# A two-block network on one core: where the state space tables and the bias table are computed

## The chip, the core and the metric

One NeuronCore of a Trainium2 chip runs the whole program in one launch. The metric is the device time of one execution in microseconds (us): the median of three executions was 3872.09 us. The program is written by hand for five engines, each with its own instruction stream: TensorE (PE in the profile, PEld for its weight loads), VectorE (DVE), ScalarE (ACT), GpSimd (POOL) and SyncE (SP), which here only issues transfers. Engines meet at semaphores alone.

## The reference, cut to what matters

```python
def s5_mixer(u, lam_re, lam_im, log_step, b_re, b_im, c_re, c_im, d, glu_w, glu_b):
    lr = jnp.minimum(lam_re, -1e-4)
    li = lam_im
    step = jnp.exp(log_step)[:, None]
    mag = jnp.exp(lr * step)
    ang = li * step
    abr = mag * jnp.cos(ang)
    abi = mag * jnp.sin(ang)
    nr = abr - 1.0
    den = lr * lr + li * li
    cr = ((nr * lr + abi * li) / den)[..., None]
    ci = ((abi * lr - nr * li) / den)[..., None]
    bbr = cr * b_re - ci * b_im
    bbi = cr * b_im + ci * b_re
    # s[t] = a * s[t-1] + bb * u[t], complex, for 32 groups of 64 states
    ...
    y = einsum(sr, c_re) - einsum(si, c_im) + d * u
...
x = first_block(...)    # rmsnorm, x @ w_in -> u and v, s5_mixer(u), pool_mixer(v), w_out, MLP
return second_block(x)  # band attention with bias = rel_table[:, clip(rel) + 128], GLA, gates
```

The state space part takes its coefficients a, Bbar and C from small arrays of 32 x 64 values. The attention of the second block adds a bias that depends on the distance between query and key only.

## The kernel before, in words

The program is a row of stages, each a block of five instruction streams (`c.stage`), and an engine enters the next stage only when all have ended the one before. The change touches the first two, which `build` calls; the third uses what they make.

**Input projection** (`input_projection`). 17 tiles of 128 tokens (the first holds 16 meta tokens) are multiplied by w_in, 1024 x 1024. Values are split in a high part, rounded on ScalarE, and a low part, made on DVE, and each product is three matmuls (lines 120 to 122). First the eight blocks of w_in are loaded by SP into a staging ring of two (line 239; block k waits until DVE has split block k-2), split by ScalarE (line 284) and DVE (line 316). SP's order is written out: cols, the first two x tiles, then the blocks with the third x tile (`fetch(2)`) after block k = 2, then `rel`, then the other x tiles (line 231). The ring of x has NX = 3 buffers; a fetch into a used one waits for ScalarE's square of its old tile (line 270) and TensorE's transposes (line 134). `turn(n)` transposes a tile on TensorE, ScalarE takes the high part (line 276), DVE the low part (line 143). ScalarE and DVE do turn(0) after block k = 2. Per tile, ScalarE then evicts u (line 302), and DVE evicts v (line 345), which is transposed again and written to vT (line 356).

POOL has little here: it makes the identity, and it waits for `ext`, the negated bias table laid out flat by two DVE operations (lines 326 and 328), writes it to memory (line 256) and spreads it to 8 x 128 rows of 768 values, `skew` (line 258, 3 MB). The attention reads skew much later. Last it copies the meta tokens' u to `u_meta` (line 262), which the tables' stage reads.

**Tables** (`ssm_tables`). 2048 states lie as 128 partitions x NQ = 16. The stage makes, in this order on DVE: the small chain (lr, angle, magnitude, sine and cosine with ScalarE's Exp and Sin, the coefficients cr and ci), operations on 128x16 values; Bbar (`bb`), from B; the powers V = C a^j, j to 8, a `complex_product` of six operations on 128x256 each; the powers W = Bbar a^j, seven more; and K plus d's diagonal. Every DVE operation waits for the one before (`ready`). TensorE multiplies Bbar with V to K (lines 636 and 638) when V is made, ScalarE evicts K (line 530) in eight parts; TensorE transposes W, and ScalarE evicts it to E (line 536). SP loads B, C and d (line 464), then um8 in 16 small loads (line 468), and when K is made copies it in eight shifted pieces into M (line 474), which POOL has cleared (line 495). SP ends the stage when um8 and M are there.

POOL builds the phase table T (`Tc`, `Ts`, 258 columns for each of the 16): from sine and cosine it squares three times, and then doubles the table, each doubling a complex product (lines 489 and 493). It starts when Bbar is made (`small_made`). Of the largest doubling, 64 to 128 columns more, POOL makes half and DVE, after K, the other half:

```python
e.wait_ge(*T_half(1))
n, m = NCH // 2 // TW * TW, 2 * TW
for lo in range(TW + 1, m, H):
```

**State space run** (`ssm_run`), the third stage: 16 steps q; TensorE turns u and multiplies by E, DVE multiplies with T and scans twice (line 738), POOL multiplies with T again, TensorE multiplies by M and V.

Of the kernel before, what the change touches and what calls it, by code (L numbers as in the profile page):

```python
# [154 lines left out]
def build(nc, t):  # L155
    ctx = ExitStack()
    with ctx:
# [26 lines left out]
def input_projection(c, u_grp, vT):  # L184
    t, bank, ident = c.t, c.bank, c.ident
    NX = 3
    tiles = [-1] + list(range(NT))
    n_all = len(tiles)
    with ExitStack() as st:
# [11 lines left out]
        n_rel = 2 * CLIP + 1  # L201
        flat_n = EXT - n_rel
        rel = c.sb(st, "rel", [NHEAD, n_rel])
        ext = c.sb(st, "ext_sb", [NHEAD, EXT])
        ext_d = c.scratch("ext", [NHEAD, EXT])
        c.skew = c.scratch("skew", [NHEAD, P, EXT])
        xv = by_time(t["x"][0])

        cols_in, rel_in = c.loads(2)
        w_in, x_in = c.loads(2), c.loads(NX)  # L210
        um_st, ext_st, skew_st = c.loads(3, "pool")
        ident_made, = c.events("pool", 1)
        squared, w_high, x_high, root, u_out = c.events("act", 5)
        meta_zero, w_low, x_low, mean_sq, rstd, v_out, vT_out, ext_made = c.events("dve", 8)
# [6 lines left out]
        def sync(e):  # L221
# [21 lines left out]
            e.dma_start(rel[:, :], t["rel_bias_2"][0]).then_inc(*rel_in.up())  # L243
# [3 lines left out]
            e.wait_ge(*skew_st(1))  # L247

        def gpsimd(e):
# [8 lines left out]
            e.dma_start(c.skew[:, :, :], bass.AP(  # L258
                tensor=ext_d[:, :].tensor, offset=0,
                ap=[[EXT, NHEAD], [0, P], [1, EXT]])).then_inc(*skew_st.up())  # L260
            e.wait_ge(*u_out(1))
            e.dma_start(c.u_meta[:, :], um[0:META, :]).then_inc(*um_st.up())

        def scalar(e):
# [39 lines left out]
        def vector(e):  # L304
# [7 lines left out]

            e.memset(xr[:, 0, :], 0.0).then_inc(*meta_zero.up())
            for k in range(KT):
# [6 lines left out]
            def last(step, n):  # L321
                return bass.AP(tensor=rel[:, :].tensor, offset=rel[:, :].offset + n_rel - 1,
                               ap=[list(rel[:, :].ap[0]), [step, n]])

            e.wait_ge(*rel_in(1))
            e.tensor_scalar(ext[:, 0:flat_n], last(0, flat_n), -1.0, None, ALU.mult,
                            ALU.bypass).then_inc(*ext_made.up())
            e.tensor_scalar(ext[:, flat_n:EXT], last(-1, n_rel), -1.0, None, ALU.mult,
                            ALU.bypass).then_inc(*ext_made.up())
# [73 lines left out]
def ssm(c, right, u_grp):  # L403
    with ExitStack() as st:
        tab = dict(
# [3 lines left out]
            Tc=c.sb(st, "Tc", [P, NQ, NCH]), Ts=c.sb(st, "Ts", [P, NQ, NCH]),  # L409
            rho=c.sb(st, "rho", [P, NQ]),  # L410
            um8=c.sb(st, "um8", [P, MCH, G]))
        ssm_tables(c, tab)
        g_tok = c.sb(right, "g_tok", [P, 2, CH, W5], F32, "right")
# [4 lines left out]
def ssm_tables(c, tab):  # L418
    t, bank, ident = c.t, c.bank, c.ident
    TW = 64  # L420
    with ExitStack() as st:
        W = [c.sb(st, f"W{x}", [P, NQ, CH, H]) for x in "ri"]
        tmp = c.sb(st, "tab_tmp", [P, 4, NQ * H])
        T_tmp = c.sb(st, "T_tmp", [P, 4, NQ * TW])
# [3 lines left out]
        sm = c.sb(st, "tab_small", [P, 24, NQ])  # L428
        d_sb = c.sb(st, "d_sb", [H, G])
        dd = c.sb(st, "d_diag", [H, G, H])  # L430
        (step, mag, ang, c1, sn, ar, ai, nai, nr, den, cr, ci, t1, t2, t3, t4, rd, r1, r2, kq, lr,
         wr, wi, _) = (sm[:, i, :] for i in range(24))
        Vr, Vi = (tab[k][:, :, :].rearrange("p q (j h) -> p q j h", h=H) for k in ("Vr", "Vi"))
        Tc, Ts = tab["Tc"], tab["Ts"]
        li = c.col("li", 0, NQ)

        def tmps(n, buf):
            return [buf[:, i, 0:NQ * n].rearrange("p (q n) -> p q n", q=NQ) for i in range(4)]

        t16, small = tmps(H, tmp), tmps(1, T_tmp)  # L440
        squares = [x[:, :, 0] for x in small]

        b_in, um8_in, m_in = c.loads(3)
        m_zero, pool_step, T_half = c.events("pool", 3)
        stepped, mags, sines, k_out, e_out = c.events("act", 5)
        dve_step, decay, angle, small_made, v_made, w_made, k_made = c.events("dve", 7)
        k_mm, w_turned = c.events("pe", 2)

        def complex_product(tt, outr, outi, xr, xi, yr, yi, tmps_, done=None):
            p1, p2, p3, p4 = tmps_  # L450
            tt(p1, xr, yr, ALU.mult)
            tt(p2, xi, yi, ALU.mult)
            tt(p3, xr, yi, ALU.mult)
            tt(p4, xi, yr, ALU.mult)
            tt(outr, p1, p2, ALU.subtract)
            if done is None:
                tt(outi, p3, p4, ALU.add)
            else:
                tt(outi, p3, p4, ALU.add, done)

        def sync(e):
            for out, src in ((B[0][:, :, :], "B_re"), (B[1][:, :, :], "B_im"),
# [14 lines left out]
            e.wait_ge(*m_in(CH))  # L477

        def gpsimd(e):
            before = None  # L480

            def made(ins, done=pool_step):
                nonlocal before
                ins.then_inc(*done.up())
                before = done(done.n)

            def tt(o, x, y, op, done=pool_step):
                e.wait_ge(*before)
                made(e.tensor_tensor(o, x, y, op), done)

            def put(fn, *args):
                e.wait_ge(*before)
                made(fn(*args))

            e.memset(tab["M"][:, :, :], 0.0).then_inc(*m_zero.up())
            before = small_made(1)
            complex_product(tt, wr, wi, c1, sn, c1, sn, squares)
            complex_product(tt, wr, wi, wr, wi, wr, wi, squares)
            complex_product(tt, wr, wi, wr, wi, wr, wi, squares)
            put(e.memset, Tc[:, :, 0], 1.0)  # L500
            put(e.memset, Ts[:, :, 0], 0.0)
            put(e.tensor_copy, Tc[:, :, 1], wr)
            put(e.tensor_copy, Ts[:, :, 1], wi)
            n = 2
            while n < NCH:
                h = n // 2
                m = min(n, NCH - n)
                complex_product(tt, Tc[:, :, n], Ts[:, :, n], Tc[:, :, h], Ts[:, :, h],
                                Tc[:, :, h], Ts[:, :, h], squares, T_half if m > TW else None)
                for lo in range(1, min(m, TW + 1), TW):  # L510
                    hi = min(lo + TW, m)
                    complex_product(tt, Tc[:, :, n + lo:n + hi], Ts[:, :, n + lo:n + hi],
                                    Tc[:, :, lo:hi], Ts[:, :, lo:hi], spread(Tc[:, :, n], hi - lo),
                                    spread(Ts[:, :, n], hi - lo), tmps(hi - lo, T_tmp))
                n *= 2

        def scalar(e):
            e.activation(step, c.col("log_step", 0, NQ), ACT.Exp).then_inc(*stepped.up())
            e.wait_ge(*decay(1))
            e.activation(mag, t1, ACT.Exp).then_inc(*mags.up())  # L520
            e.activation(tab["rho"][:, :], t1, ACT.Exp, scale=float(CH)).then_inc(*mags.up())
            for i, out in enumerate((sn, c1)):
                e.wait_ge(*angle(i + 1))
                e.activation(out, r1, ACT.Sin).then_inc(*sines.up())
# [14 lines left out]
        def vector(e):  # L539
# [19 lines left out]
            def stt(o, x, k, y, op1, op2):  # L559
                ready()  # L560
                made(e.scalar_tensor_tensor(o, x, k, y, op1, op2))

            def angle_in_range(shift):
                ts(kq, ang, shift, 1 / (2 * math.pi), ALU.add, ALU.mult)
                ts(kq, kq, ROUND, None, ALU.add, ALU.bypass)
                ts(kq, kq, ROUND, None, ALU.subtract, ALU.bypass)
                stt(r1, kq, -TWO_PI_HI, ang, ALU.mult, ALU.add)
                stt(r1, kq, -TWO_PI_LO, r1, ALU.mult, ALU.add)
                ts(r1, r1, shift, None, ALU.add, ALU.bypass)
                ts(r1, r1, PI_LOW, -PI_LOW, ALU.min, ALU.max, angle)  # L570

# [2099 lines left out]
```

## Time and profile before

| | |
|---|---|
| three executions | 3870.68, 3872.09, 3889.64 us; median 3872.09 |
| the profiled execution, its own time | 3886.32 us |
| its span | 3884.6 us |
| mean clock granted to TensorE | 0.947 of full speed |
| TensorE busy | 3508.8 us (90%) |
| DVE, ScalarE, POOL busy | 1766.7 (45%), 1096.6 (28%), 499.0 us (13%) |

The profile is one execution, recorded instruction by instruction; its time is 14.2 us over the median of the three executions without it. "L345" is line 345 of the kernel; "a<-b" reads "writes tile a from tile b"; in brackets stands how long the engine was idle before the instruction and what ended that. A line such as 143 or 489 belongs to a helper that many places use, so tiles tell them apart. The granted clock is given as a share of 2.4 GHz; it is 1.0 or 0.5 (1.2 GHz) at any moment, and values in between are means.

### The profile page before, as it was taken

Reading aid. Unit: us, or ns where it says so; the run is one execution under the profiler, and the core shown is the slowest. Engines: PE = TensorE matmul, PEld = TensorE weight load, DVE = VectorE, ACT = ScalarE, POOL = GpSimd, SP = SyncE. Lnnn points to the kernel's source line nnn. Section 1 sums busy time; section 2 is a strip of 40 time slices with the busy share of each in tenths; the row PEclk is TensorE's granted clock in tenths of the full one; section 3 lists DMA queues with packets and bytes.
Section 4 is the critical chain, followed back from the end, with each engine's and each line's share of the span. In section 5 each row is a group of like instructions: output and inputs, shape, how many; then the busy total and the mean of one; then the engine's idle time right before and its main releaser. Section 6 shows DMA issues by size and latency. Waiting matters only on the chain. (4 is left out here: it accounts for less than half of the span.)

```text
span 3884.6 us, 42963 instructions
## 1 busy us (share of the span) xinstructions
PE 3508.8 (90%) x17428; PEld 2848.2 (73%) x17428; DVE 1766.7 (45%) x2608; ACT 1096.6 (28%) x1851; POOL 499.0 (13%) x570
## 2 busy tenths in 40 slices
PE   7965869899999998899999989999998699779997
PEld 6843448688888886788888867777676588668886
DVE  2266554534444447544444443232232377533333
ACT  3211342211111113111111123333343366522222
POOL 0036400000000001000000003111010256201111
PEclk9975989899999999999999999999999799889999
DMA  3100022421111123211111034332232344232120
GB/s 127 38 6 13 6 81 93 166 73 49 49 49 49 49 65 103 82 49 49 46 48 49 28 120 156 101 134 96 88 125 80 114 120 99 90 112 71 53 71 22
DMA packets 217043, 293.26 MB, mean 75 GB/s; under 512 B 28032, under 2 KB 157848, under 8 KB 214784
## 3 DMA queue, kind: packets, MB, share of 16 engines
q1 hardware_dynamic: 204352, 249.43, 21.4%
q0 software_dynamic: 10192, 32.71, 2.2%
q10 hardware_dynamic: 2304, 8.39, 0.5%
q8 instruction: 139, 2.28, 0.2%
q14 instruction: 56, 0.46, 0.0%
HBM read 226.20 MB, written 66.25 MB: 75 GB/s over the span
## 5 line engine op out<-in xcount | busy, mean ns | idle before, releaser
L120 PE MATMUL bank<-n_hi,gate_up_lo 128*128 128x512 f32 x1408 | 547.9, 389 | 0.0
L122 PE MATMUL bank<-n_hi,gate_up_hi 128*128 128x512 f32 x1408 | 547.7, 389 | 0.0
L121 PE MATMUL bank<-n_lo,gate_up_hi 128*128 128x512 f32 x1408 | 547.7, 389 | 0.0
L1341 DVE TENSOR_TENSOR ff_acc<-ff_acc,bank 128x1024 f32<-128x1024 f32 x352 | 418.3, 1218 | 28.0 <-PE bank L122 4.3
L1329 DVE TENSOR_TENSOR ff<-silu,bank 128x512 f32<-128x512 f32 x88 | 60.5, 688 | 624.4 <-PE bank L122 611.2
L120 PEld LDWEIGHTS bank<-n_hi,gate_up_lo 128*128 128x128 f32 x1408 | 264.4, 188 | 54.9
L121 PEld LDWEIGHTS bank<-n_lo,gate_up_hi 128*128 128x128 f32 x1408 | 264.3, 188 | 54.8
L122 PEld LDWEIGHTS bank<-n_hi,gate_up_hi 128*128 128x128 f32 x1408 | 264.3, 188 | 54.9
L120 PE MATMUL bank<-down_hi,ff_lo 128*128 128x512 f32 x704 | 276.8, 393 | 17.0 <-DVE ff_acc L1341 8.5
L121 PE MATMUL bank<-down_lo,ff_hi 128*128 128x512 f32 x704 | 275.6, 391 | 0.0
L122 PE MATMUL bank<-down_hi,ff_hi 128*128 128x512 f32 x704 | 275.4, 391 | 0.0
L143 DVE TENSOR_TENSOR pw_lo<-pw_stage,pw_hi 128x1024 fp32r<-128x1024 f32 x56 | 77.2, 1379 | 308.9 <-ACT pw_hi L1742 308.9
L120 PE MATMUL bank<-pw_hi,hT_lo 128*128 128x512 f32 x512 | 205.9, 402 | 0.7 <-DVE pw_lo L143 0.7
L121 PE MATMUL bank<-pw_lo,hT_hi 128*128 128x512 f32 x512 | 201.3, 393 | 0.0
L122 PE MATMUL bank<-pw_hi,hT_hi 128*128 128x512 f32 x512 | 201.1, 393 | 0.0
L1279 ACT ACTIVATE ff_hi<-ff 128x512 fp32r<-128x512 f32 x88 | 55.6, 632 | 483.7 <-DVE ff L1329 483.7
L1765 ACT ACTIVATE p_ring<-bank 128x512 f32<-128x512 f32 (+1 forms) x116 | 69.0, 595 | 401.9 <-PE bank L122 386.2
L1143 POOL TENSOR_TENSOR ff_acc<-ff_acc,row_lin_g 128x1024 f32<-128x1024 f32 x16 | 42.3, 2676 | 1041.0 <-ACT ff_acc L1109 1041.0
L120 PEld LDWEIGHTS bank<-down_hi,ff_lo 128*128 128x128 f32 x704 | 133.2, 189 | 46.0 <-DVE ff_acc L1341 9.2
L1269 ACT ACTIVATE down_hi<-ff_stage 128x1024 fp32r<-128x1024 f32 x44 | 46.6, 1060 | 401.5 <-PE bank L122 401.5
L120 PE MATMUL bank<-hT_hi,pw_lo 128*128 128x512 f32 x384 | 154.0, 401 | 0.0
L122 PEld LDWEIGHTS bank<-down_hi,ff_hi 128*128 128x128 f32 x704 | 133.1, 189 | 27.9
(361 smaller groups left out, 7245.7 us busy)
## 6 DMA issues: line engine op xcount, KB each, us to landing
pw_stage<-in_w_in SPq DMA_DIRECT2D x56, 512.0 KB, 4.5
ff_stage<-in_w_gate SPq DMA_DIRECT2D x44, 512.0 KB, 4.0
ff_stage<-in_w_up SPq DMA_DIRECT2D x44, 512.0 KB, 5.4
ff_stage<-in_w_down SPq DMA_DIRECT2D x44, 512.0 KB, 3.5
x_ring<-in_x SPq DMA_DIRECT2D x16, 512.0 KB, 3.6
x_res<-in_x SPq DMA_DIRECT2D x16, 512.0 KB, 3.5
h<-x_res ACTq DMA_DIRECT2D x16, 512.0 KB, 2.6
z<-h SPq DMA_DIRECT2D x16, 512.0 KB, 4.4
```

Of the source, the lines that this page charges most:

```text
L120: e.matmul(out, lhs[1], rhs[0], start=first, stop=False)
L121: e.matmul(out, lhs[0], rhs[1], start=False, stop=False)
L122: return e.matmul(out, lhs[0], rhs[0], start=False, stop=last)
L143: return e.tensor_tensor(lo, src, hi.bitcast(F32), ALU.subtract)
L1143: e.tensor_tensor(acc[:, i, :], acc[:, i, :], self.lg[:, :], ALU.mult).then_inc(*self.h_g.up())
L1269: e.activation(wd_hi[:, :], wst[:, 2, :], ACT.Copy).then_inc(*d_high.up())
L1279: e.activation(f_hi[:, J % 2, nh * W5:(nh + 1) * W5], ff[:, nh, :], ACT.Copy).then_inc(*f_high.up())
L1329: e.tensor_tensor(ff[:, nh, :], sil[:, nh, :], bank(2 * nh + 1), ALU.mult).then_inc(*mult.up())
L1341: e.tensor_tensor(both, both, banks[pair][:, :, :], ALU.add).then_inc(*added.up())
L1765: e.activation(o_sb[0:rows, cnt % 2, :], bank(bank_of["product", n, m])[0:rows, :], ACT.Silu if name in ("ag", "gg") else ACT.Copy, scale= ...
```

## The change

The small chain (with its Exp and Sin on ScalarE) and T move into the input projection; the bias table moves from there into the tables' stage. T is now built by POOL alone, in pieces of TW = 32 columns instead of 64, once DVE has made the small values and split all weights: its temporaries lie in the staging ring of the weights. DVE does no part of T. The ring of x shrinks from three buffers to two. In the projection the small chain stands in pieces between the splits of the weights: on DVE 9 operations after block 0, 7 after block 3, and 16 (`discretise`) after block 7, before turn(1); on ScalarE an Exp after block 0, two after block 1, a Sin after blocks 3 and 5. In the tables' stage `rel` is SP's first load, the two operations for ext are DVE's first, POOL sends ext and skew after it has cleared M, and SP waits for skew at the end of the stage.

```diff
@@ build
+                    early = keep_u.enter_context(ExitStack())
+                    tab = ssm_steps(c, keep_u, early)
-                    input_projection(c, u_grp, vT)
-                    g_tok = ssm(c, right, u_grp)
+                    input_projection(c, u_grp, vT, tab)
+                    g_tok = ssm(c, right, u_grp, tab, early)
@@ input_projection
-    NX = 3
+    NX = 2
+    TW = 32
+        T_tmp = w_st[:, :, :].rearrange("p a (b c) -> p (a b) c", b=2)
@@ sync
-            e.dma_start(rel[:, :], t["rel_bias_2"][0]).then_inc(*rel_in.up())
...
-            e.wait_ge(*skew_st(1))
@@ gpsimd
-            e.wait_ge(*ext_made(2))
-            e.dma_start(ext_d[:, :], ext[:, :]).then_inc(*ext_st.up())
-            e.wait_ge(*ext_st(1))
-            e.dma_start(c.skew[:, :, :], bass.AP(
...
             e.wait_ge(*u_out(1))
             e.dma_start(c.u_meta[:, :], um[0:META, :]).then_inc(*um_st.up())
+            before = small_made(1)
...
+            e.wait_ge(*w_low(KT))
+            complex_product(tt, wr, wi, c1, sn, c1, sn, squares)
...
+            while n < NCH:
+                h = n // 2
+                m = min(n, NCH - n)
+                complex_product(tt, Tc[:, :, n], Ts[:, :, n], Tc[:, :, h], Ts[:, :, h],
+                                Tc[:, :, h], Ts[:, :, h], squares)
+                for lo in range(1, m, TW):
+                    hi = min(lo + TW, m)
+                    complex_product(tt, Tc[:, :, n + lo:n + hi], Ts[:, :, n + lo:n + hi],
+                                    Tc[:, :, lo:hi], Ts[:, :, lo:hi], spread(Tc[:, :, n], hi - lo),
+                                    spread(Ts[:, :, n], hi - lo), tmps(hi - lo))
+                n *= 2
@@ scalar
+                if k == 0:
+                    e.activation(step, c.col("log_step", 0, NQ), ACT.Exp).then_inc(*stepped.up())
+                if k == 1:
+                    e.wait_ge(*decay(1))
+                    e.activation(mag, t1, ACT.Exp).then_inc(*mags.up())
+                    e.activation(tab["rho"][:, :], t1, ACT.Exp, scale=float(CH)).then_inc(
+                        *mags.up())
                 if k == 2:
                     turn(0)
+                if k in (3, 5):
+                    i = (k - 3) // 2
+                    e.wait_ge(*angle(i + 1))
+                    e.activation((sn, c1)[i], r1, ACT.Sin).then_inc(*sines.up())
@@ vector
+                if k == 0:
+                    ts(lr, c.col("lr", 0, NQ), -1e-4, None, ALU.min, ALU.bypass)
+                    e.wait_ge(*stepped(1))
+                    tt(t1, lr, step, ALU.mult, decay)
+                    tt(ang, li, step, ALU.mult)
+                    angle_in_range(0.0)
                 if k == 2:
                     turn(0)
+                if k == 3:
+                    e.wait_ge(*sines(1))
+                    angle_in_range(math.pi / 2)
+            discretise()
-            e.wait_ge(*rel_in(1))
-            e.tensor_scalar(ext[:, 0:flat_n], last(0, flat_n), -1.0, None, ALU.mult,
...
@@ ssm_tables, sync
+            e.dma_start(rel[:, :], t["rel_bias_2"][0]).then_inc(*rel_in.up())
             for out, src in ((B[0][:, :, :], "B_re"), (B[1][:, :, :], "B_im"),
...
             e.wait_ge(*m_in(CH))
+            e.wait_ge(*skew_st(1))
@@ gpsimd
             e.memset(tab["M"][:, :, :], 0.0).then_inc(*m_zero.up())
+            e.wait_ge(*ext_made(2))
+            e.dma_start(ext_d[:, :], ext[:, :]).then_inc(*ext_st.up())
+            e.wait_ge(*ext_st(1))
+            e.dma_start(c.skew[:, :, :], bass.AP(
...
@@ vector
+            e.wait_ge(*rel_in(1))
+            e.tensor_scalar(ext[:, 0:flat_n], last(0, flat_n), -1.0, None, ALU.mult,
...
             e.wait_ge(*b_in(5))
...
             tt(K[0:H, :, 0:H], K[0:H, :, 0:H], dd[:, :, :], ALU.add, k_made)
-            e.wait_ge(*T_half(1))
-            n, m = NCH // 2 // TW * TW, 2 * TW
-            for lo in range(TW + 1, m, H):
...
```

`discretise` holds the 16 operations from `tt(ar, mag, c1, ...)` to `tt(ci, t1, rd, ...)`, unchanged. The arithmetic of the tables is the same as before, apart from the size of the pieces of T.

## Rows read from the trace of the kernel before

**Rows 1.** The page: busy time of each engine, share of the span, instructions.
```profile
PE 3508.8 (90%) x17428; PEld 2848.2 (73%) x17428; DVE 1766.7 (45%) x2608; ACT 1096.6 (28%) x1851; POOL 499.0 (13%) x570
```

**Rows 2.** Windows by stage: length, busy us of PE, PEld, DVE, ACT, POOL; clock.
```profile
31.20:39.30 8.10, 8.01 (x28) 6.42 (x29) 2.00 (x7) 3.93 (x7) 2.30 (x3) 0.77 0.41 120
39.30:236.50 197.20, 195.60 (x957) 163.80 (x955) 50.30 (x94) 44.86 (x89) 0.00 (x0) 1.00 0.14 47
236.50:334.60 98.10, 26.59 (x160) 19.79 (x160) 90.24 (x158) 12.57 (x23) 75.77 (x119) 0.55 0.17 18
```

**Rows 3.** Timeline of DVE, tables' stage: start us, us, instruction.
```profile
236.83 3.50 DVE L557 TENSOR_SCALAR tab_small<-cols 128x16 f32<-128x16 f32 x1 [0.33 <-PEq L93]
...
247.82 0.42 DVE L553 TENSOR_TENSOR tab_tmp<-tab_small,Br 128x256 f32<-128x256 f32 x1
...
272.94 0.29 DVE L608 COPY Wr<-Bbarr 128x256 f32<-128x256 f32 x1
...
301.79 2.01 DVE L553 TENSOR_TENSOR tab_tmp<-tab_small,Wr 128x256 f32<-128x256 f32 x1
...
311.12 0.68 DVE L553 TENSOR_TENSOR K<-K,d_diag 16x512 f32<-16x512 f32 x1
...
334.15 0.41 DVE L553 TENSOR_TENSOR Ts<-tab_tmp 128x240 f32<-128x240 f32 x1
```

**Rows 4.** Timeline of POOL in the tables' stage.
```profile
250.63 1.70 POOL L489 TENSOR_TENSOR T_tmp<-tab_small 128x16 f32<-128x16 f32 x4 [10.33 <-DVE Bbari L553]
...
301.55 1.97 POOL L489 TENSOR_TENSOR T_tmp<-Tc,Ts 128x1008 f32<-128x1008 f32 x1
```

**Rows 5.** Timeline of SP's queue, which issues transfers.
```profile
11.33 14.16 SPq L239 DMA_DIRECT2D win_stage<-in_w_in  x5
25.54 0.39 SPq L243 DMA_DIRECT2D rel<-in_rel_bias  x1
...
239.82 1.72 SPq L464 DMA_DIRECT2D d_sb<-in_d  x1
```

**Rows 6.** Transfers of three stretches: issues, KB each, median us to landing.
```profile
win_stage<-in_w_in SPq DMA_DIRECT2D x8, 512.0 KB, 3.6
...
skew<-ext POOLq DMA_DIRECT2D x1, 3072.0 KB, 19.6
...
d_sb<-in_d SPq DMA_DIRECT2D x1, 2.0 KB, 3.0
...
M_intra<-K SPq DMA_DIRECT2D x1, 32.0 KB, 3.0
```

**Rows 7.** Timeline of ScalarE, tables' stage: the last eviction of K.
```profile
294.37 0.59 ACT L530 ACTIVATE K<-bank 16x512 f32<-16x512 f32 x1 [1.95 <-PE bank L638]
```

**Rows 8.** Tile M_intra, its copies: ns min/median/max, first and last start us.
```profile
L474 SPq DMA_DIRECT2D M_intra<-K x8: 615/1640/2481, 311.9 to 323.3; - x8
```

**Rows 9.** Timelines of ScalarE and DVE while the weights of w_in load.
```profile
14.76 1.04 ACT L270 ACTIVATE sq_junk<-x_ring 128x1024 f32<-128x1024 f32 x1
...
16.76 1.15 ACT L284 ACTIVATE win_hi<-win_stage,cols 128x1024 fp32r<-128x1024 f32 x1
...
29.95 1.28 DVE L316 SCALAR_TENSOR_TENSOR win_lo<-win_stage,cols,win_hi 128x1024 fp32r<-128x1024 f32 x1 [1.92 <-ACT win_hi L284]
```

**Rows 10.** Groups by shape, two stretches: busy us, mean ns, idle before.
```profile
L345 DVE TENSOR_SCALAR v_tok<-bank,rs 128x512 f32<-128x512 f32 x16 | 12.0, 751 | 138.1 <-PE bank L122 138.1
...
L557 DVE TENSOR_SCALAR tab_small<-tab_small 128x16 f32<-128x16 f32 x12 | 2.1, 174 | 0.7 <-ACT tab_small L524 0.3
...
L524 ACT ACT_TABLE_LOAD x1 | 1.3, 1283 | 0.0
```

**Rows 11.** Windows after the tables: DVE's scans of line 738 alone, then all engines.
```profile
349.00:383.00 34.00, 4.24 (x6) 0.50 0.00 0
383.00:417.00 34.00, 6.70 (x11) 1.00 0.00 1
...
349.00:383.00 34.00, 31.94 (x89) 16.95 (x85) 12.73 (x31) 4.90 (x10) 16.49 (x24) 0.50 0.00 0
```

More of the change, by code:

```diff
@@ L181, in build, with complex_product, input_projection @@
         output_block(c)
-def input_projection(c, u_grp, vT):
+def complex_product(tt, outr, outi, xr, xi, yr, yi, tmps, done=None):
+    p1, p2, p3, p4 = tmps
+    tt(p1, xr, yr, ALU.mult)
+    tt(p2, xi, yi, ALU.mult)
+    tt(p3, xr, yi, ALU.mult)
+    tt(p4, xi, yr, ALU.mult)
+    tt(outr, p1, p2, ALU.subtract)
+    if done is None:
+        tt(outi, p3, p4, ALU.add)
+    else:
+        tt(outi, p3, p4, ALU.add, done)
+def input_projection(c, u_grp, vT, tab):
     t, bank, ident = c.t, c.bank, c.ident
-    NX = 3
+    NX = 2
+    TW = 32
     tiles = [-1] + list(range(NT))
@@ L200, in input_projection @@
         rs = c.sb(st, "rs", [P, NT + 1])
[L201 to L206, printed above, removed]
+        (step, mag, ang, c1, sn, ar, ai, nai, nr, den, cr, ci, t1, t2, _, _, rd, r1, _, kq, lr, wr,
+         wi, _) = (tab["small"][:, i, :] for i in range(24))
+        li = c.col("li", 0, NQ)
+        Tc, Ts = tab["Tc"], tab["Ts"]
+        T_tmp = w_st[:, :, :].rearrange("p a (b c) -> p (a b) c", b=2)
         xv = by_time(t["x"][0])
-        cols_in, rel_in = c.loads(2)
+        cols_in, = c.loads(1)
         w_in, x_in = c.loads(2), c.loads(NX)
[L211 to L214, printed above, removed]
+        um_st, = c.loads(1, "pool")
+        ident_made, pool_step = c.events("pool", 2)
+        squared, w_high, x_high, root, u_out, stepped, mags, sines = c.events("act", 8)
+        (meta_zero, w_low, x_low, mean_sq, rstd, v_out, vT_out, dve_step, decay, angle,
+         small_made) = c.events("dve", 11)
         x_turned, product, v_turned = c.events("pe", 3)
@@ L408, in ssm @@
             M=c.sb(st, "M_intra", [P, G, P]),
[L409 to L410 removed]
             um8=c.sb(st, "um8", [P, MCH, G]))
         ssm_tables(c, tab)
+        early.close()
         g_tok = c.sb(right, "g_tok", [P, 2, CH, W5], F32, "right")
@@ L437, in tmps @@
[L437 to L446, printed above, removed]
-        k_mm, w_turned = c.events("pe", 2)
@@ L449, in complex_product @@
[L449 to L459, printed above, removed]
+        n_rel = 2 * CLIP + 1
+        flat_n = EXT - n_rel
@@ new lines, in ssm_tables @@
+        rel = c.sb(st, "rel", [NHEAD, n_rel])
+        ext = c.sb(st, "ext_sb", [NHEAD, EXT])
+        ext_d = c.scratch("ext", [NHEAD, EXT])
+        c.skew = c.scratch("skew", [NHEAD, P, EXT])
+        ar, ai, nai, cr, ci = (tab["small"][:, i, :] for i in (5, 6, 7, 10, 11))
+        Vr, Vi = (tab[k][:, :, :].rearrange("p q (j h) -> p q j h", h=H) for k in ("Vr", "Vi"))
+        t16 = [tmp[:, i, :].rearrange("p (q n) -> p q n", q=NQ) for i in range(4)]
+        b_in, um8_in, m_in, rel_in = c.loads(4)
@@ L461, in sync @@
+        ext_st, skew_st = c.loads(2, "pool")
+        m_zero, = c.events("pool", 1)
+        k_out, e_out = c.events("act", 2)
+        dve_step, v_made, w_made, k_made, ext_made = c.events("dve", 5)
+        k_mm, w_turned = c.events("pe", 2)
         def sync(e):
+            e.dma_start(rel[:, :], t["rel_bias_2"][0]).then_inc(*rel_in.up())
             for out, src in ((B[0][:, :, :], "B_re"), (B[1][:, :, :], "B_im"),
@@ L477, in sync @@
             e.wait_ge(*m_in(CH))
+            e.wait_ge(*skew_st(1))
         def gpsimd(e):
[L480 to L493, printed above, removed]
@@ L495, in gpsimd @@
-            e.memset(tab["M"][:, :, :], 0.0).then_inc(*m_zero.up())
[L496 to L515, printed above, removed]
@@ L517, in scalar @@
-        def scalar(e):
[L518 to L524, printed above, removed]
+            e.memset(tab["M"][:, :, :], 0.0).then_inc(*m_zero.up())
@@ L597, in vector, with last @@
-            tt(ci, t1, rd, ALU.mult)
+            def last(step, n):
+                return bass.AP(tensor=rel[:, :].tensor, offset=rel[:, :].offset + n_rel - 1,
+                               ap=[list(rel[:, :].ap[0]), [step, n]])
+            e.wait_ge(*rel_in(1))
+            e.tensor_scalar(ext[:, 0:flat_n], last(0, flat_n), -1.0, None, ALU.mult,
+                            ALU.bypass).then_inc(*ext_made.up())
+            e.tensor_scalar(ext[:, flat_n:EXT], last(-1, n_rel), -1.0, None, ALU.mult,
+                            ALU.bypass).then_inc(*ext_made.up())
```

133 lines of the change are left out of this document (75 added, 58 removed).

## The prediction

> **What bounds the kernel now.** I read the busy shares first, then the stages around the change, then each engine's timeline inside them, and last the transfers. Over the whole span TensorE is busy 90% [rows 1], a mean that hides the stage that the change empties. The tiles of the input projection are pure TensorE: from 39.3 to 236.5 us it is busy 195.6 of 197.2 us and POOL does nothing [rows 2]. In the tables' stage, 236.5 to 334.6 us, TensorE has 26.6 us of work at a mean clock of 0.55, DVE 90.2 and POOL 75.8 of 98.1 us [rows 2]. No other stage overlaps this one, so its length counts in full. It ends with DVE, whose last product starts at 334.15 [rows 3]. The chain is: small values until 247.8, Bbar and the powers V until 272.94, the powers W until 308.3, the sum into K at 311.12 [rows 3], then half of T's last doubling, which DVE takes over from POOL. In W a product of 256 columns takes 2.01 us where it takes 0.42 us in Bbar [rows 3]; beside it POOL has a product of 1008 columns of 1.97 us [rows 4]. The two engines hold each other up.
>
> **The tables' stage after the change,** counted from 236.8, where its first instructions start.
> (1) Start. DVE no longer has the small chain, so Bbar waits for the five loads of B, C and d. The last, d, is issued at 239.82 [rows 5] and lands 3.0 us later [rows 6], at 242.8. The load of rel, 0.39 us [rows 5], now goes ahead of them on SP, and B, C, d and the 16 loads of um behind it move back by that; nobody waits for um. The two operations that lay out ext fit in front of Bbar even behind POOL's clearing of M, beside which DVE's first operation took 3.50 us [rows 3]. Bbar starts at +6.4 instead of +11.0 (247.82): -4.6.
> (2) V. Unchanged, 25.1 us to 272.94 [rows 3]; POOL had only short operations beside it.
> (3) K. Bbar and V are 55 operations in 25.1 us, 0.46 each. W's 44, alone, make 20 us instead of 35.3, and the diagonal of d 0.7 (as the sum into K, of the same shape). But K's last eviction starts at 294.37 and takes 0.59 us [rows 7], 22.0 us after V, with TensorE at half clock. So K's products bind now, not W: the sum into K starts 22.0 us after V instead of 38.2 (311.12 - 272.94), -16.2. At full clock W would bind and 1.3 us more would go.
> (4) End. K is done at 311.8. The eight copies into M are issued from 311.9 to 323.3 [rows 8] and the last lands 3.0 us later [rows 6], at 326.3, 14.5 us after K. Before, DVE went on until 334.6, 22.8 us after K. Now the copies end the stage, and SP's wait for them is the last: -8.3. W's transposes end under them.
> (5) The bias table. ext and skew go through POOL's queue here. Skew took 19.6 us to land [rows 6]. With ext issued near +4 and skew, which waits for it, at +8 to +10, both are down by +30. The stage ends near +69; that is the cover, and I cost them at nothing.
> Sum of the stage: -29.1.
>
> **The input projection after the change** pays for it.
> (a) The ring of x has two buffers. On SP the third fetch stands between the weights k = 2 and k = 3 and now waits for ScalarE's square of the first tile, which stands behind the split of k = 2: it starts at 14.76 [rows 9] and is read out by 15.9. All later weights queue behind that wait. The load of k = 3 was issued at 11.33 [rows 5]; now x goes out at 16.0 and k = 3 at 16.5. Such a load took 3.6 us in the median [rows 6], which gives 20.1; if x in front adds a third of that, 21.3. I take 20.8, nearer the second, since x is certainly in front. The split of k = 3 began at 16.76 [rows 9]: +4.0 (bounds +3.3 and +4.5). From there the two stage buffers keep their old pace.
> (b) The small chain lies in waits for weights: on DVE 9 operations after k = 0 and 7 after k = 3, 0.174 us each [rows 10], 0.21 with the gap, so 1.9 and 1.5 us; on ScalarE five activations and two table loads of 1.28 us [rows 10]. Each load of weights leaves both engines idle for longer. Nothing; DVE's last split, which began at 29.95 [rows 9], begins at 34.
> (c) The last 16 small operations, 3.4 us, less 0.6 for ext, which leaves, stand before the low half of tile 0's transposes. Their cover is the first product, 8.0 us of TensorE from 31.2 to 39.3 [rows 2]; without it they would cost 2.8 us.
> (d) TensorE's clock. In those 8.1 us its mean is 0.77 [rows 2], after waits for weights, which now get a little longer. The same work at full clock is 6.2 us, -1.9, at half clock 12.5, +4.4. I take 0, the nearest row being these very products behind gaps of the same length.
> (e) T on POOL, 142 operations: 82 of 16 columns (four in 1.70 us [rows 4], 0.46 each with the gap), 18 of 48 to 240 at 0.6, and 42 of about 500 at 1.2 to 1.3, an estimate: half of the 1.97 for 1008 [rows 4] and 0.25 of fixed cost. That is 102 us, from about 42 to 144, in a stage that lasts until 240; nobody waits for it. The copy of u_meta stands ahead of it in POOL's queue, only T behind its wait for the small values.
> (f) DVE beside that POOL is idle 138.1 us in front of 16 products' ends [rows 10], 8.6 us a tile. Five operations a tile, each held up by one POOL operation of 1.3 us, make 6.5: hidden.
> (g) Two buffers in the steady state: a fetch starts once TensorE has turned the tile two ahead, some 24 us before it is needed, and lands in 3.6 us [rows 6]: hidden.
> Sum of the projection: +4.0.
>
> **Total.** -29.1 + 4.0 = -25.1 us. The profiled execution took 3886.3 us (span 3884.6 and 1.7 around it), 14.2 above the median of 3872.1. So 3861.2 against it and **3847.0** against the median. About 0.5%, 19.4 us, is what a measurement of this kernel can tell from no change: the line is 3852.7.
>
> **Rivals.**
> A, the forecast: -20 to -30 us.
> B, the bias table held up. If POOL can't write its descriptors beside DVE's work, skew goes out only when DVE is done, near +54, and lands at +75 instead of a stage end of +69: -25.1 + 6 = -19, 3853. With (d) at its bound it is -15, 3857. For it: DVE's first operation took 3.50 us beside POOL's clearing [rows 3], so they share something. Against: no row shows a transfer held so, and DVE leaves a gap behind each operation. The Trainium skill ("SBUF — State Buffer", the box on DVE blocking DMA) speaks against step (5): a VectorE operation in a two-port mode keeps GpSimd from writing descriptors. By that rule, stretched over all of DVE's work here, B is the case.
> C, the stage behind. Its scans come two to a step: 6 from 349 to 383 us at a granted clock of 0.50, 11 in the next 34 us at 1.00 [rows 11], so 11.3 us a step against 6.2, though TensorE is busy 31.94 of the first 34.0 us [rows 11]. If the stage, starting earlier, meets full clock, those three steps give 15 us: -40, 3832. That the profiled execution is 14 us over the median speaks for such scatter. The Trainium skill ("TensorE: Matmul & The Clock Gate", Part 1) says that sustained work releases the throttle; by it C would be the rule. The rows contradict it for 34 us, so the chance stays small.
> D, slower: the same place the other way. If the half clock holds for ten more of the stage's 16 steps, 10 x 5.1 = 51 us, the kernel is at 3898. It decides from five further steps (25.5 us), which eat the gain. Against: from 383 to 417 every step has full clock [rows 11].
> E, the change doesn't shorten anything: T on POOL would have to last 200 us instead of 102. Nothing speaks for it.
>
> **How the numbers follow.** A 0.60, C 0.13, B and one to four slow steps of D 0.22, D in full 0.05. Executions scatter, so 0.57 of A's 0.60 is beyond the line. Faster 0.57 + 0.13 = 0.70; same 0.03 + 0.22 = 0.25; slower 0.05. The range goes from C's 3832 to B with (d) and one or two slow steps, 3857 + 7 = 3864.
>
> **What would show it.** Right: the tables' stage lasts 68 to 71 us and SP's wait for the copies into M ends it; Bbar starts 6 to 7 us into it; DVE waits 1 to 2 us for K's evictions; W's products take 0.43 us; POOL works from about 42 to 144 us with TensorE still 99% busy; the last split of weights begins near 34. Wrong: a stage that ends with skew (B); TensorE idle between tiles (f, g); a T far longer than 102 us; a last split after 36; or a half-clock stretch behind the tables that is longer or shorter and hides the gain (C, D).

## The result and the profile after

| | before | changed |
|---|---|---|
| median of 20 executions each, side by side | 3886.02 us | 3871.31 us |
| lowest and highest | 3870.68 to 3893.45 | 3848.61 to 3881.49 |
| profiled execution | 3886.32 | 3870.34 |
| mean granted clock, profiled execution | 0.947 | 0.947 |

The ratio is 0.9958, 95% interval 0.9945 to 0.997: 0.42% or 16 us faster (the medians lie 14.7 us apart), inside the 0.5% that the prediction called no change. The predicted 3847.0 us, its range (3832 to 3864) and the likeliest case (faster by over 0.5%) all missed; of the predicted -25.1 us, 16.0 came in the profiled execution.

Both kernels have two levels. Of the 20 executions of before five lie at 3870.68 to 3875.23 and fifteen at 3881.83 to 3893.45; of the changed kernel three lie at 3848.61 to 3852.25 and seventeen at 3863.3 to 3881.49. The three had a mean granted clock of 0.951 to 0.954, the seventeen of 0.944 to 0.950.

The timelines of SP, ScalarE, DVE and POOL in the input projection; then SP's waits and the same engines in the tables' stage, which now runs from 241.87 to 311.35 us:

```profile
15.90 0.33 SPq L247 DMA_DIRECT2D x_ring<-in_x  x1
16.27 13.39 SPq L255 DMA_DIRECT2D win_stage<-in_w_in  x5
```

```profile
20.81 1.15 ACT L332 ACTIVATE win_hi<-win_stage,cols 128x1024 fp32r<-128x1024 f32 x1 [3.98 <-DMA win_stage<-in_w_in]
21.98 1.28 ACT L346 ACT_TABLE_LOAD   x1
...
294.61 0.59 ACT L599 ACTIVATE K<-bank 16x512 f32<-16x512 f32 x1 [1.95 <-PE bank L670]
```

```profile
34.08 1.28 DVE L428 SCALAR_TENSOR_TENSOR win_lo<-win_stage,cols,win_hi 128x1024 fp32r<-128x1024 f32 x1 [2.01 <-ACT win_hi L332]
...
44.31 0.75 DVE L458 TENSOR_SCALAR v_tok<-bank,rs 128x512 f32<-128x512 f32 x1 [3.94 <-PE bank L122]
...
243.44 2.21 DVE L633 TENSOR_SCALAR ext_sb<-rel 8x511 f32<-8x511 f32 x1 [1.85 <-DMA rel<-in_rel_bias]
...
248.05 0.42 DVE L622 TENSOR_TENSOR tab_tmp<-tab_small,Br 128x256 f32<-128x256 f32 x1 [2.20 <-DMA d_sb<-in_d]
...
291.76 0.43 DVE L622 TENSOR_TENSOR tab_tmp<-tab_small,Wr 128x256 f32<-128x256 f32 x1
...
295.23 0.68 DVE L622 TENSOR_TENSOR K<-K,d_diag 16x512 f32<-16x512 f32 x1 [1.41 <-ACT K L599]
311.35 0.17 DVE L752 COPY U_ring<-um 128x4 f32<-128x4 f32 x1 [15.44 <-PEq L93]
```

```profile
42.15 1.14 POOL L280 TENSOR_TENSOR win_stage<-tab_small 128x16 f32<-128x16 f32 x4
...
127.30 0.23 POOL L280 TENSOR_TENSOR Ts<-win_stage 128x16 f32<-128x16 f32 x1
241.87 3.51 POOL L585 MEMSET M_intra<- 128x4096 f32 x1 [114.34 <-POOLq L93]
...
248.50 1.12 POOL L589 DMA_DIRECT2D skew<-ext  x1 [1.79 <-DMA ext<-ext_sb]
```

```profile
SPq L576 <- DVE K L622: 26.0, 1, 26.0
SPq L582 <- DMA M_intra<-K: 2.2, 1, 2.2
```

The stage is what was forecast, seen in four places: Bbar waits for d (2.20 us), W's product takes 0.43 us where it took 2.01 [rows 3], the sum into K waits 1.41 us for ScalarE's eviction, and SP's last wait is for the copies into M. The windows by stage (length, busy of PE, PEld, DVE, ACT, POOL, granted clock, DMA share, GB/s), as [rows 2] for before:

```profile
44.30:127.60 83.30, 83.30 (x409) 69.87 (x408) 20.57 (x41) 21.09 (x42) 72.80 (x135) 1.00 0.16 45
127.60:241.50 113.90, 112.38 (x549) 93.78 (x547) 29.77 (x53) 23.76 (x47) 0.00 (x0) 1.00 0.10 28
...
241.87:311.35 69.48, 26.01 (x160) 19.31 (x161) 45.46 (x104) 8.89 (x16) 5.21 (x3) 0.55 0.36 71
```

T costs the projection nothing: TensorE is never idle in the 83.3 us beside POOL, and the tiles take 197.2 us, as before. What went wrong lies behind the tables. First before, then the changed kernel; windows of DVE's scans alone (two to a step; length, busy and count, granted clock), from the stage's start to the last change of clock, and from there to its last scan:

```profile
334.88:383.00 48.12, 6.79 (x10) 0.54 0.00 1
383.00:448.20 65.20, 12.79 (x21) 1.00 0.00 1
```

```profile
311.35:381.70 70.35, 8.94 (x14) 0.50 0.00 1
381.70:434.30 52.60, 10.23 (x17) 1.00 0.00 0
```

Where the 16.0 us come from: projection +5.0 (the stage starts at 241.87 instead of 236.83), tables' stage -28.6 (98.1 to 69.5), so the run stage starts 23.5 us earlier; to its last scan it then takes 122.95 us instead of 113.3, +9.6; everything later -2.1. In the changed kernel five steps are slow instead of three: their scans start 9.3 to 10.9 us after those of the step before (9.5 to 10.9 in the kernel before), where they come 6.3 us apart at full clock. All windows inside that stretch are at 0.50:

```profile
311.00:318.00 7.00, 4.12 (x16) 2.20 (x16) 2.98 (x9) 1.19 (x2) 0.00 (x0) 0.50 0.01 2
318.00:325.00 7.00, 3.03 (x12) 1.57 (x13) 4.72 (x11) 1.88 (x2) 4.28 (x7) 0.50 0.00 0
...
345.00:381.00 36.00, 33.26 (x95) 18.27 (x94) 11.06 (x29) 6.22 (x14) 12.61 (x19) 0.50 0.00 1
```

In the first two steps TensorE waits (4.12 and 3.03 us busy of 7.0); later it is busy 33.26 of 36.0 us.

### The profile page after: what moved, and what is told of

Same layout as the page of the kernel before. It is cut to its first block and busy times, and to the rows that moved or that the text cites. A ratio compares the mean times of both kernels' runs of the same rounds, so it can differ in the third digit from the quotient of the medians.

```text
span 3868.4 us, 42959 instructions
## 1 busy us (share of the span) xinstructions
PE 3517.6 (91%) x17428; PEld 2851.8 (74%) x17428; DVE 1724.5 (45%) x2584; ACT 1094.7 (28%) x1850; POOL 500.4 (13%) x594
```

## The experiments

The question was why the run stage gave 9.6 us back, and what each term of the sum is worth without it. Three theories: the half clock is left over from the nearly idle tables' stage; it comes from TensorE's pauses in the run stage's first steps; or it has to do with neither. "Busy" below means needless transposes of a tile on TensorE into a bank that nobody reads; they change no result. Kernels of one line ran on one chip, with before beside them.

| chip | before | kernels, median (executions) |
|---|---|---|
| 1 | 3888.36 (19) | e1 3869.53 (12), e2 3863.91 (8), e3 3858.97 (6), e4 3849.39 (6) |
| 2 | 3888.76 (17) | e5 3874.68 (12), e6 3847.63 (6), e7 3848.46 (4), e8 3842.98 (6) |
| 3 | 3887.28 (11) | e9 3846.29 (6), e10 3870.12 (1) |
| 4 | 3886.66 (7) | e11 3838.64 (4), e12 3853.79 (1) |

**e1, the changed kernel again.** No edit.

> The changed kernel as it is, to see how its executions spread beside those of before on one chip. Theory 1 (the stages around the tables gave 23.5 us, 334.9 to 311.4 at the start of the state space run, and the run gave 9.6 back because five of its steps instead of three ran at half clock): two levels for each kernel, one for executions with the half-clock steps and one without, about 3886 and 3872 before, 3872 and 3849 after, that is 14 us apart where both have the steps and 23 where neither has. Theory 2 (the stages gave less than their windows show, and the run of steps is as in before): one level each, 15 us apart throughout, and the time of an execution has nothing to do with its mean clock.

Ratio 0.9957 (0.994 to 0.9974), the same as the first time. Its profiled execution, 3881.66 us, has the same five slow steps; what it has over 3870.34 lies at half clock much later, from 719.8 us on. One execution of 12 was at 3848.7.

**e2, busy to the end of the tables' stage,** behind W's transposes:

```diff
                       ident).then_inc(*w_turned.up())
+            e.wait_ge(*k_out(8))
+            for _ in range(85):
+                turns(e, bank(4), [ident[:, :]], ident)
```

> The changed kernel with 85 needless transposes of the identity on TensorE behind W's transposes, some 10 us of work at full clock, so that it isn't idle while the copies into M land. Theory 1a (the idle time ahead of the state space run decides): the run starts at full clock and its steps stay 6.3 us apart; 5 x 4.6 = 23 us less than the changed kernel, near 3848. Theory 1b (the waits in its own first two steps decide, since TensorE waits 2.6 and 3.2 us there): the run starts at full clock, falls to half within two steps, and the time stays near 3870. Theory 3 (the half clock lasts to some moment of the program, whatever TensorE did): no change, 3870. If the transposes run at half clock they end after the copies and add up to 8 us.

3863.91 us, ratio 0.9939 (0.992 to 0.9959). The run stage starts at full clock at 310.2 us; the clock is at half from 311.4 to 314.8 and again from 318.3 to 369.5, and four steps are slow. The scans up to 381.7 us: 16, at a mean of 0.61, where the changed kernel has 14.

```profile
311.35:381.70 70.35, 10.62 (x16) 0.61 0.00 1
```

**e3, busy in the first steps of the run stage** alone:

```diff
+                    for _ in range((10, 16, 16)[q] if q < 3 else 0):
+                        turns(e, bank(1), [u_grp[:, 0, 0, :, :]], ident)
                     e.wait_ge(*u_out(q + 1))
```

> The changed kernel with 10, 16 and 16 needless transposes on TensorE in the first three steps of the state space run, into a bank that nobody reads yet, in front of its wait for the inputs. Theory 1b (the waits in the first steps decide): the clock rises within them and stays, the steps from the third on are 6.3 us apart, near 3849. Theory 1a (the idle time ahead decides) and theory 3: no gain, 3870 to 3873, at half clock each transpose lengthens a first step by up to 0.2 us.

3858.97 us, ratio 0.9939 (0.9916 to 0.9962), from 3850.16 to 3868.59. The profiled execution, 3850.16 us, has no slow step at all: 22 scans where the changed kernel has 14, though TensorE did nothing at the end of the tables' stage.

```profile
311.35:381.70 70.35, 15.67 (x22) 0.98 0.00 1
```

**e4, both.**

> Both sets of needless transposes. Theories 1a and 1b: the state space run has full clock from its first step to its last, 3847 to 3850 in every execution, and no second level. Theory 3: 3870 as before these edits, with the slow steps ending at the same time, about 380 us into the program. Theory 2: no change either, since the steps aren't where the gain went.

3849.39 us, ratio 0.992 (0.9897 to 0.9942); four of six executions at 3847.7 to 3850.1. Both together give 20 us (3869.53 to 3849.39), nearly as much as the two levels of the changed kernel lie apart. Which place weighs more is not settled by the times: e2's median is 5.6 us below e1's and e3's 10.6, but their ratios to before are the same (0.9939). Only the two recorded executions, with four slow steps and none, speak for the first steps. The third theory, neither of the two, falls.

**e5, the kernel before made busy the same way** (170 transposes, and 10, 16, 16), to see what the change is worth when the clock is no longer in it.

> The kernel before the change with needless transposes in the same two places: 170 of them, some 19 us, behind W's transposes (it is idle there for 21 us) and 10, 16, 16 in the first three steps of the state space run. By theory 1 the three half-clock steps of before go, 3 x 5 = 15 us: most executions near 3871 instead of 3887. Against the changed kernel with both sets (3849.4) that leaves 22 to 24 us, the full worth of the change in the stages at equal clock. By theory 2 (the stages gave only some 16 us) it would come out near 3865, 16 above the other.

3874.68 us, ratio 0.9977 (0.9961 to 0.9992); nine of 12 executions at 3871.9 to 3879.2, near before's own lower level (3870.68 to 3875.23). Between the medians of e5 and e4, on two chips, lie 25.3 us, between their profiled executions (3874.41 and 3850.13) 24.3: with little half clock left in either, the change is worth about the forecast's -25.1.

**e6, the third fetch of x behind the weights k = 4,** on top of e4:

```diff
-                if k == 2:
+                if k == 4:
                     fetch(2)
```

> The changed kernel with both sets of needless transposes and one edit more: on SP the third x tile is fetched after block k = 4 of the weights instead of k = 2. If the wait of that fetch is the whole price of the projection, the split of k = 3 starts near 16.8 to 17 again instead of 20.8, DVE's last split near 30 instead of 34.1, and the tables' stage starts at 237 to 238 instead of 241.9: 4 us less, 3845 where the other has 3849. If the small operations in the waits or the clock after them cost it, the start of the tables stays above 240.

SP now issues three weights in a row, and ScalarE splits k = 3 when it did before the change, at 16.74 us [rows 9]:

```profile
9.97 6.20 SPq L255 DMA_DIRECT2D win_stage<-in_w_in  x3
16.28 0.36 SPq L247 DMA_DIRECT2D x_ring<-in_x  x1
```

```profile
16.74 1.15 ACT L332 ACTIVATE win_hi<-win_stage,cols 128x1024 fp32r<-128x1024 f32 x1 [0.24 <-DMA win_stage<-in_w_in]
```

The tables' stage starts at 237.25 instead of 241.23 in e4: -4.0, which is term (a). The median shows 1.8 of it (3847.63), since two of the six executions lie higher; the lowest are 3842.32 and 3847.73.

**e7, the bias table back in the projection** (the state space part alone), on top of e4: `rel`, `ext` and `skew` as in the kernel before, with ext laid out in the first rows of v_tok.

> The state space part of the change alone (with both sets of needless transposes): rel, ext and skew are back in the input projection, ext laid out in the first rows of v_tok, which waits for its copy. The bias table's own price in the tables' stage is then read off: I expect Bbar 0.4 us earlier against the stage's start, the 16 loads of um issued in 8 to 9 us instead of 23.5, no change behind them, so 69.1 instead of 69.5 us for the stage and the projection as long as before (the start of the tables at 241.9 within 0.5). Theory B of the prediction (skew holds the stage) would need more than 1 us less.

3848.46 us. The tables' stage takes 69.2 us with and 69.4 without the bias table (241.35 to 310.55, and 241.23 to 310.60). SP's queue, e7 and then e4:

```profile
244.29 1.33 SPq L586 DMA_DIRECT2D d_sb<-in_d  x1
245.67 8.35 SPq L590 DMA_DIRECT2D um<-u_meta  x16
```

```profile
244.49 1.42 SPq L568 DMA_DIRECT2D d_sb<-in_d  x1
245.95 23.78 SPq L572 DMA_DIRECT2D um<-u_meta  x16
```

Beside skew the 16 loads of um take 23.8 us instead of 8.4 to issue, but K is not made before 295: hidden. In the changed kernel skew, issued at 248.50, landed after 20.0 us, some 43 us before the stage's end. Rival B falls, and term (5) is 0.2 us.

**e8, K copied into M in two halves,** on top of e4 with 30 transposes. The sum into K's first 16 groups moves up behind the fourth product of W, and SP copies them while the rest is made:

```diff
+                if s == CH - 5:
+                    e.wait_ge(*k_out(4))
+                    tt(K[0:H, 0:G // 2, 0:H], K[0:H, 0:G // 2, 0:H], dd[:, 0:G // 2, :], ALU.add, k_made)
...
+            for half in range(2):
+                gs = slice(half * G // 2, (half + 1) * G // 2)
+                e.wait_ge(*k_made(half + 1))
+                for s in range(CH):
```

> The changed kernel with needless transposes (30 and 10, 16, 16) and K copied to M in two halves of 16 groups: DVE adds the diagonal to the first half after the fourth round of W, when four of the eight evictions are done, and SP's first eight copies go out then. If K's chain (products, evictions, copies) ends the stage, as read in the profile, the second eight copies start as before at +54 but carry half the bytes: 7 us instead of 14.5, and the stage is 62 to 63 us instead of 69.5, the time near 3842. If each copy costs its issue whatever its size, 16 of them take longer and nothing is gained.

3842.98 us, ratio 0.9896 (0.9876 to 0.9917). The stage takes 62.8 us instead of 69.4:

```profile
285.14 0.41 DVE L624 TENSOR_TENSOR K<-K,d_diag 16x256 f32<-16x256 f32 x1
...
294.71 0.41 DVE L624 TENSOR_TENSOR K<-K,d_diag 16x256 f32<-16x256 f32 x1 [0.89 <-ACT K L601]
303.83 0.17 DVE L761 COPY U_ring<-um 128x4 f32<-128x4 f32 x1 [8.71 <-PEq L93]
```

DVE's idle time at the end is 8.71 us, where it was 15.44. The chain K, copies, landing is what ends the stage (term 4): shortening it alone shortens the stage.

**e9, all together:** e6's order, e8's halves, busy with 30 and 10, 16, 16.

> The changed kernel with three edits together: the third fetch of x behind the weights k = 4, K's copies into M in two halves, and TensorE busy with needless transposes to the end of the tables' stage (30) and in the first three steps of the stage behind it (10, 16, 16). If the three prices are independent: the tables' stage starts at 237.2 (4.0 earlier than with the third fetch behind k = 2) and lasts 62.8 us (6.6 less than with one wait for K), so the next stage starts at 300 and all its steps take 6.2 to 6.4 us; 3849.4 - 4.0 - 6.6 = 3838.8 us, 46 to 50 us below the kernel before measured beside it (ratio 0.987 to 0.988). If one of them was only hidden by another (the weights' gain eaten by a longer wait for d, or the halves by T on POOL or skew), the next stage starts after 302 and the time is 3843 or more.

The sum held: the tables' stage starts at 237.0 and ends at 299.2. The time did not: 3846.29 us, from 3833.3 to 3852.56, and in the profiled execution the half clock was back, from 311.6 to 335.7 us, with two slow steps (9.1 and 10.9 us). TensorE's timeline shows where:

```profile
305.62 0.65 PE L798 MATMUL bank<-U_ring,Er 128*64 128x257 f32 x4 [1.32 <-DVE U_ring L761]
306.07 0.63 PE L798 MATMUL bank<-U_ring,Ei 128*64 128x257 f32 x4
306.64 2.40 PE L134 MATMUL bank<-ident,u_grp 128*128 128x128 f32 x20
311.49 0.90 PE L798 MATMUL bank<-U_ring,Er 128*64 128x257 f32 x4 [2.45 <-issue]
312.11 1.13 PE L798 MATMUL bank<-U_ring,Ei 128*64 128x257 f32 x4
```

The transposes left pauses of 1.32 and 2.45 us, and the clock fell right behind the second. But the profiled executions of e3 to e8 had the same two pauses: in e4, e7 and e8 the clock fell there for 3.4 us only, in e3, e5 and e6 it did not fall. The second pause in e4, then in e3:

```profile
322.86 1.07 PE L792 MATMUL bank<-U_ring,Er 128*64 128x257 f32 x4 [2.45 <-issue]
```

```profile
325.00 0.66 PE L789 MATMUL bank<-U_ring,Er 128*64 128x257 f32 x4 [2.45 <-issue]
```

**e11, these pauses filled:** `(10, 26, 36)[q]` in place of `(10, 16, 16)[q]`.

> The three edits of the last all-together kernel, with 10, 26 and 36 needless transposes in the first three steps of the stage behind the tables instead of 10, 16 and 16. In the trace of that kernel TensorE still had two idle stretches there, 1.32 us ahead of step 1's products and 2.45 us ahead of step 2's, and the granted clock fell to half right behind the second, for 23.9 us (3 to 4 slow steps). Theory (the pauses of the first steps, behind the nearly idle tables' stage, bring the half clock): with the pauses filled no step is slow in the profiled execution, the scans come 6.2 to 6.5 us apart from the start, and the median falls from 3846.3 to 3836 to 3841. Rival (the half clock comes from something else, such as the heavier work itself, and the kernels without slow steps were lucky): the profiled execution has again 10 to 30 us of half clock in the first 80 us of the stage, and the median stays at 3844 or more.

3838.64 us, ratio 0.9879 (0.985 to 0.9908), and no slow step. The same windows, e9 and then e11:

```profile
311.00:318.00 7.00, 6.51 (x17) 3.44 (x18) 4.69 (x10) 0.00 (x0) 4.53 (x7) 0.55 0.00 0
318.00:325.00 7.00, 6.31 (x20) 3.22 (x19) 1.99 (x7) 1.19 (x2) 3.87 (x6) 0.50 0.00 0
```

```profile
306.54 0.66 PE L798 MATMUL bank<-U_ring,Er 128*64 128x257 f32 x4 [0.23 <-DVE U_ring L761]
...
312.42 0.65 PE L798 MATMUL bank<-U_ring,Er 128*64 128x257 f32 x4 [0.28 <-issue]
```

```profile
311.00:318.00 7.00, 6.19 (x35) 3.83 (x33) 5.74 (x11) 1.08 (x2) 4.41 (x7) 1.00 0.00 0
318.00:325.00 7.00, 5.88 (x32) 3.69 (x34) 4.85 (x11) 1.84 (x5) 5.09 (x8) 1.00 0.00 1
```

That these two pauses bring the half clock is likely by this, but not shown: six of seven recorded executions with them had no slow step either, and e9's fastest execution (3833.3) is as fast as e11's (3833.4). What e11 adds is that none of its four executions lies above 3841.18, where four of e9's six do.

e11 is the best version here: 48 us below the kernel before, 33 below the change (3871.31), of which 4.0 are e6's and 6.6 e8's.

**e10 and e12, K's products at full clock:** the changed kernel with 200, then 255 transposes ahead of the wait for V.

> The changed kernel with 200 needless transposes on TensorE while DVE makes Bbar and V, so that K's products start behind sustained work. Theory (step 3 of the prediction): K's products bind the sum into K only because TensorE runs them at half clock; at full clock the sum starts 20.7 us after V's end (W's 44 products and the diagonal of d on DVE) instead of 22.05, with no wait for ScalarE left, and the stage is 1.3 us shorter: 68.1 instead of 69.4. Rival: TensorE keeps half clock there in spite of the work, as it does in the steps behind the tables, and the sum still starts 22 us after V. If the transposes run over into V's end, K starts late by as much and the stage is longer.

e10 missed: 200 end at 265.6 us, TensorE is idle for 7.68 us, and K's products start at half clock, 0.60 us for two (0.39 at full clock in e12).

```profile
273.27 0.60 PE L670 MATMUL bank<-Vr,Bbarr 64*16 64x128 f32 x2 [7.68 <-DVE Vi L622]
```

> The changed kernel with 255 needless transposes ahead of K's products instead of 200. With 200 they ended at 265.6, TensorE then was idle 7.7 us, its clock fell to half, and K's products ran at half clock. With 255 they end at about 272.2, within 1.5 us of V's end. Theory (step 3 of the prediction): K's products, then at full clock, no longer bind: the sum into K starts 20.7 us after V's end instead of 22.05, without a wait for ScalarE. Rival (the clock falls in K's products in spite of the unbroken work, since every one of them reads only 16 columns): half clock during K and 22 us again.

```profile
273.31 0.39 PE L670 MATMUL bank<-Vr,Bbarr 64*16 64x128 f32 x2 [2.20 <-DVE Vi L622]
...
275.52 0.60 PE L670 MATMUL bank<-Vr,Bbarr 64*16 64x128 f32 x2
```

```profile
293.24 0.68 DVE L622 TENSOR_TENSOR d_diag<-d_sb,ident 16x512 f32<-16x512 f32 x1
294.03 0.68 DVE L622 TENSOR_TENSOR K<-K,d_diag 16x512 f32<-16x512 f32 x1
```

With a pause of 2.20 us they start at full clock. The clock still falls to half among them, from 275.5 to 282.3 us, as the rival had it, but for that long only: the sum into K follows the diagonal without a wait, 20.7 us after V's end (273.29) instead of 22.05. So the half clock of TensorE is why K binds in the changed kernel, by 1.3 us. The single time of e12, 3853.79, is no price of this edit: its half clock behind the tables ended at 336.8 us, after one slow step instead of five, though nothing was added there.

## Why the prediction was right or wrong

**Wrong: the base.** The step "this execution stands 14.2 us above the median of 3872.1, so 3847.0 against the median". The median of three was an execution of the lower level; that of 20 is 3886.02, and the profiled execution, which I took for the odd one, was the usual one. Against it the same -25.1 gives 3861, 10 us from what was measured. I had written that the 14 us "speak for such scatter" (rival C) and still priced the rows of one level and added the sum to the other. Of the 24.3 us between 3847.0 and 3871.31 this step is 13.9. That the lower level is the executions without slow steps is argued, not shown, since no execution of it was recorded for either kernel: before's three slow steps cost 15 us by [rows 11] and its levels lie 15 apart (3886 and 3871), the changed kernel's five cost some 24 (122.95 us to the last scan, 99.1 in e4) and its levels lie 22 apart (3871 and 3849); the kernels kept busy come out near these lower levels; and the granted clocks fit, 0.951 to 0.954 in the changed kernel's three fastest executions, 0.953 in e3's recorded one without slow steps, 0.947 in the recorded one with five.

**Wrong: the stage behind the tables.** The forecast took its slow steps as unchanged; five instead of three gave back 9.6 us. This is rival D in the small, "one to four slow steps", which stood inside the 0.22 with B, at 5.1 us a step; two cost 9.6. The other 0.8 us of the 10.4 that are left beside the base is the sum of small differences. With it the profiled execution's difference comes out: -25.1 + 1.6 (terms, below) + 9.6 - 2.1 (later stages) = -16.0. D's argument against, that every step from 383 to 417 us has full clock [rows 11], said nothing on a stage that starts 23.5 us earlier. The half clock ended at almost the same time of the run, 383 and 382 us, in both kernels, but it is not tied to that moment: in e2, e9 and e12 it ended at 369.5, 335.7 and 336.8 us. What the recorded executions show is that too little work for TensorE in the run stage's first steps brings the slow ones: all six recorded executions without transposes in its first steps have them (before, the changed kernel, e1, e2, e10, e12), and of the eight with transposes there only e9's has. Which pause starts the half clock, and what ends it, stays open: in the changed kernel it lasted through 36 us in which TensorE was busy for 33.26. The Trainium skill ("TensorE: Matmul & The Clock Gate", Part 1) says that sustained work releases the throttle; e11, at 1.00 with its pauses filled, agrees, and those 36 us at 0.50 do not. Rival C, full clock behind the tables, got a small chance on these rows; it did not come in the profiled execution, but three of the changed kernel's 20 executions, 34 to 37 us below before's median, may be cases of it (forecast: -40).

**Right: the tables' stage,** -28.6 against -29.1.

| term | forecast | measured |
|---|---|---|
| (1) Bbar starts, into the stage | 6.4 | 6.2 |
| (2) V | 25.1 | 25.1 |
| (3) sum into K after V | 22.0 | 22.05; 20.7 with K's products mostly at full clock (e12) |
| (4) end after K | 14.5 | 15.4; halves 8.7 (e8) |
| (5) bias table | 0 | 0.2 (e7) |

The two engines did hold each other up. By the Trainium skill ("SBUF — State Buffer", "Who interferes with whom") a tensor_tensor with both inputs in SBUF and a GpSimd operation that reads SBUF exclude each other; 2.01 us beside POOL's 1.97 us [rows 3, 4] and 0.43 alone agree. The same section gives tensor_tensor no two-port mode, so the rule on blocked descriptors, which I stretched over all of DVE's work to make rival B, did not reach it: skew was issued at 248.50 between DVE's products and landed in 20.0 us.

**Right but for 1.0 us: the projection,** +5.0 against +4.0. (a) the split of k = 3 began at 20.81 (forecast 20.8), the last split at 34.08 (34), and e6 takes 4.0 of it back. (b) held; one new table load was needed, not two. (c) held: beside the 16 small operations TensorE was busy 8.88 of 9.00 us. (d) was most of the missing part: the first product ended 4.85 us later (v_tok at 44.31, before 39.46) and the last split only 4.1, so it ran 0.7 us longer, inside the bound of +4.4. TensorE was at half clock for the first 4.9 us of it, before for the first 3.6. (e) T took 85.4 us, from 42.15 to 127.53, not 102: I priced 82 operations of 16 columns at 0.46 us apart, a row taken beside DVE's products; here they come 0.31 apart, which is 12 of the 17 us. (f) and (g) held: TensorE was busy 83.30 of 83.30 us beside T.

## What to carry to other kernels

Before adding a forecast to a median, ask which executions the median is made of: where a few executions fall in two groups, price and compare within the group that the profile belongs to. Here a stage in which TensorE is nearly idle had a tail of slow steps in the next one. When such a stage is shortened, count the slow steps behind it anew, and try work for TensorE at its end and in the next stage's first steps: the two together (e4 against e1) were worth 20 us, more than the change. And when a ring loses a buffer, look at what else its queue carries: moving one fetch behind two loads gave 4.0 us of the projection back.

## What was not expected of the hardware

TensorE stayed at half clock for the first 70.35 us of the run stage although it was busy for 60.4 of them, and in e12, without an edit there, for 26.7. Sixteen loads of 2 KB on SP's queue took 23.8 us to issue instead of 8.4 beside one 3 MB copy on POOL's queue (e4, e7). A product of 16 columns on POOL came every 0.31 us in the projection, where DVE was busy 20.57 of 83.30 us, and every 0.46 us beside DVE's products.
